# Layer 1's weight pieces loaded two jobs ahead, and the top-k selections scan squared signs in place of an equality pass

**Profile.** How to read it: one execution, slowest core, us unless ns; L and a number is a source line. 1 busy time by engine, 2 the same in 40 slices (tenths; PEclk the granted TensorE clock), 3 DMA queues, 4 the chain that set the end, 5 groups by cost and what they waited for, 6 DMA issues and landing times.

```text
span 1291.5 us, 19427 instructions
## 1 busy us (share of the span) xinstructions
PE 1269.8 (98%) x6746; PEld 1089.2 (84%) x6746; DVE 814.7 (63%) x1587; ACT 594.9 (46%) x1173; POOL 509.6 (39%) x690
## 2 busy tenths in 40 slices
PE   9999999999999999999999999999899999999997
PEld 8888889999998888888888887887789998888885
DVE  7444545555556736546888789989878776344233
ACT  8422145454454214213355566684666664134222
POOL 1631044554546633333410523232566657432200
PEclk9999999999999999999999999999999999999999
DMA  6232432121112432322321323243222212431123
GB/s 211 76 114 82 123 114 67 49 74 50 57 33 66 131 98 82 98 72 80 110 67 42 98 85 104 89 128 99 92 82 83 74 43 73 139 106 41 50 65 90
DMA packets 94640, 111.16 MB, mean 86 GB/s; under 512 B 10193, under 2 KB 56529, under 8 KB 94545
## 3 DMA queue, kind: packets, MB, share of 16 engines
q1 hardware_dynamic: 94544, 109.92, 27.6%
HBM read 78.96 MB, written 27.79 MB: 83 GB/s over the span
## 4 chain that ended last, share of the span: by engine, by line
PE 79%; DVE 13%; ACT 5%; issue 2%; POOL 0%; DVEq 0%; POOLq 0%; ACTq 0%
PE psum L2050 22%; PE psum L2051 22%; PE psum L2052 22%; PE psum L2288 5%; ACT psum L1560 4%; DVE gz L1945 3%; PE psum L2272 3%; DVE act_lo L1673 2%; PE psum L2256 2%; DVE p L1681 1%; DVE psum L1682 1%; PE psum L2114 1%; DVE bits_u L1961 1%; DVE cs L2000 1%; DVE bits_u L1953 1%
## 5 line engine op out<-in xcount | busy, mean ns | idle before, releaser
L2050 PE MATMUL psum<-act_hi,ring_lo 128*128 128x512 f32 x640 | 251.6, 393 | 2.6 <-POOL ring_lo L1401 1.6
L2052 PE MATMUL psum<-act_hi,ring_hi 128*128 128x512 f32 x640 | 249.3, 390 | 0.0
L2051 PE MATMUL psum<-act_lo,ring_hi 128*128 128x512 f32 x640 | 249.2, 389 | 0.0
L1398 POOL CAST ring_hi<-raw 128x512 fp32r<-128x512 f32 x120 | 81.6, 680 | 347.6 <-DMA raw<-in_dsa_w_in 176.5
L2050 PE MATMUL psum<-ring_hi,act_lo 128*128 128x512 f32 x432 | 170.0, 394 | 2.2 <-POOL ring_lo L1401 2.2
L2051 PE MATMUL psum<-ring_lo,act_hi 128*128 128x512 f32 x432 | 169.0, 391 | 0.0
L2052 PE MATMUL psum<-ring_hi,act_hi 128*128 128x512 f32 x432 | 168.9, 391 | 0.0
L1401 POOL TENSOR_TENSOR ring_lo<-raw,ring_hi 128x512 fp32r<-128x512 f32 x120 | 161.8, 1348 | 9.7
L1673 DVE TENSOR_TENSOR act_lo<-psum,act_hi 128x512 fp32r<-128x512 f32 (+2 forms) x228 | 124.9, 574 | 57.6 <-ACT act_hi L1463 31.2
L2050 PEld LDWEIGHTS psum<-act_hi,ring_lo 128*128 128x128 f32 x640 | 120.2, 188 | 28.5 <-POOL ring_lo L1401 2.1
L2052 PEld LDWEIGHTS psum<-act_hi,ring_hi 128*128 128x128 f32 x640 | 120.2, 188 | 25.5
(11 more groups left out here) (313 smaller groups left out, 2554.4 us busy)
## 6 DMA issues: line engine op xcount, KB each, us to landing
raw<-in_dsa_w_in SPq DMA_DIRECT2D x48, 256.0 KB, 3.1
gz<-z_scratch SPq DMA_DIRECT2D x16, 512.0 KB, 3.4
raw<-in_ple_w_gate SPq DMA_DIRECT2D x32, 256.0 KB, 3.1
raw<-in_mla_w_in SPq DMA_DIRECT2D x19, 256.0 KB, 3.0
xr<-in_x_t SPq DMA_DIRECT2D x16, 256.0 KB, 6.1
z_scratch<-gz SPq DMA_DIRECT2D x16, 256.0 KB, 2.1
raw<-in_mla_w_out SPq DMA_DIRECT2D x16, 256.0 KB, 3.0
p<-in_x_t SPq DMA_DIRECT2D x16, 256.0 KB, 3.0
```

Of the source, the lines that this page charges most:

```text
L1398: last = nc.gpsimd.tensor_copy(dst, src[:, c0:c0 + cols])
L2050: nc.tensor.matmul(dst, lhs(1), rhs(0), start=start, stop=False)
L2051: nc.tensor.matmul(dst, lhs(0), rhs(1), start=False, stop=False)
L2052: return nc.tensor.matmul(dst, lhs(0), rhs(0), start=False, stop=stop)
```

**Old kernel.**

| quantity | value |
|---|---|
| median of 3 runs | 1292.39 us (1291.6 to 1292.79) |
| the profiled execution, its own time | 1293.26 us |
| its span in the profile | 1291.5 us |
| PE busy | 1269.8 us (98%) |
| PEld busy | 1089.2 us (84%) |
| DVE busy | 814.7 us (63%) |
| ACT busy | 594.9 us (46%) |
| POOL busy | 509.6 us (39%) |
| mean granted clock of TensorE | 0.998 |

**Task.**

```python
def rmsnorm(x, g):
    y = x * rsqrt(mean(x * x, axis=-1, keepdims=True) + NORM_EPS)
    return y * g

# DEPTH = 2: layer 0 uses the MLA branch, layer 1 the DSA branch
for i in range(DEPTH):
    h = rmsnorm(x, norm_in[i])
    y = mla_branch(h, ...) if i % 2 == 0 else dsa_branch(h, ...)
    x = x + y
    gate = sigmoid(rmsnorm(x, ple_norm[i]) @ ple_w_gate[i])
    x = x + (p[i] @ ple_w_proj[i]) * gate
return rmsnorm(x, final_norm)

# the DSA branch: SEQ 1024, D_MODEL 1024, 8 heads of 128, 2 kv heads, 8 index heads of 64
q, k, v, qi, ki, wi, z = split(h @ w_in)          # z is 1024 wide
q, k, qi, ki = rope(q), rope(k), rope(qi), rope(ki)
# for each block of 128 queries
logits = einsum('bqhd,bkd->bqhk', qi, ki) * 64 ** -0.5
score = einsum('bqhk,bqh->bqk', relu(logits), wi * 8 ** -0.5)
score = where(causal, score, -inf)
_, idx = top_k(score, 256)                        # ties: the lowest index first
o = softmax(q @ k[idx] * 128 ** -0.5 where valid) @ v[idx]
return (o * silu(z)) @ w_out
```

**Modification.** The change has three parts. The weight pieces of the chunks that follow the two q chunks and the first gate chunk of layer 1 are requested two jobs ahead (job 0 asks for pieces 0, 1 and 2, job j for piece j + 2). Gate job 5 takes two rounds of the search instead of one; the last step of the search goes with gate job 7, and the selections with gate jobs 8 to 13, where they went with 8, and 9 to 14. In a selection ACT, after the pass of signs with its sum (L1570), squares the signs into a buffer of their own; DVE has no equality pass any more and scans the squares, adding -1 at each key, in place. The new semaphore `apart` tells DVE that the squares are there.

```diff
--- before.py
+++ after.py
@@ -54,7 +54,7 @@
 SEARCH = [2, 3, 4, 5, 6, 7]
 ACT_TILES = [5, 6, 7]
 KV_EARLY = 3
-TWO_ROUNDS = (1, 3)
+TWO_ROUNDS = (1, 3, 5)
 MASKS = [0, 1, 4, 5, 2, 3, 6, 7]
 SELECT = [6, 4, 7, 3, 5, 2]
 TWO_PI = 2 * np.pi
@@ -99,7 +99,7 @@
...
 
 
 class Step:
@@ -167,9 +167,9 @@
             return None
         return split_at[g - RAW_SLOTS if g - RAW_SLOTS >= KD else g % RAW_SLOTS]
 
-    def ahead(chunk, job):
-
-        for d in ([0, 1] if job == 0 else [job + 1] if job + 1 < KD else []):
+    def ahead(chunk, job, lead=1):
+
+        for d in (range(lead + 1) if job == 0 else [job + lead] if job + lead < KD else []):
             w(chunk, d)
 
     def small_piece(kind, res, k, **kw):
@@ -253,7 +253,7 @@
         for job in range(8):
             st = search_begin() if lay else None
             if prefetch:
-                ahead(next_chunk(lay, i), job)
+                ahead(next_chunk(lay, i), job, 1 + lay)
             slot = job % 2
             if lay == 0:
                 proj(lay, i, job, ["zr"], {"zr": 1, "zs": 1, "z_st%d" % slot: 1}, slot=slot, base=base)
@@ -818,7 +818,7 @@
             search()
     for i in (3, 4):
         for t in range(T):
-            ahead(next_chunk(1, i), t)
+            ahead(next_chunk(1, i), t, 2)
             slot = t % 2
             st = search_begin()
             rope_job(1, i, t, slot, extra_inc={"st%d" % slot: 1}, base=(i - 3) * CW, st_before=now["st%d" % slot])
@@ -837,7 +837,7 @@
     first_q = {}
 
     after_bits = [("last_step", {"thr": 1}, {})]
-    after_bits += [("sel", {"found": 1, "sgn": 1}, {"t": t, "side_free": max(0, j - 1)}) for j, t in enumerate(SELECT)]
+    after_bits += [("sel", {"found": 1, "sgn": 1, "apart": 1}, {"t": t, "side_free": max(0, j - 1)}) for j, t in enumerate(SELECT)]
     k_ready, v_ready, early, p0_stored = {}, {}, [], []
 
     def v_prep(g, ld, act_free):
@@ -848,7 +848,7 @@
     def z_extra(k):
         if k in TWO_ROUNDS:
             search()
-        if not bits and 8 <= k < 14 and after_bits:
+        if not bits and 7 <= k < 14 and after_bits:
             kind, incs, kw = after_bits.pop(0)
             add(kind, incs, **kw)
             if kw.get("t") in order[:2]:
@@ -867,8 +867,6 @@
             for qb in order[:2]:
                 ps = att["n"] % 3
                 early.append((0, qb, e_step(s_step(1, 0, qb, max(first_q["ready"], k_ready[0]), first=True, mask=mask_made[qb])), ps))
-            kind, incs, kw = after_bits.pop(0)
-            add(kind, incs, **kw)
             p0_stored.extend(gate_free[j] for j in range(2))
     ld = t2_load("q", 0, ("b_full", now["b_full"]))
     k0 = add("k0_load", {"k0_ld": 1}, stored=q_stored)
@@ -1145,6 +1143,9 @@
             if s.n["lay"] == 1 and s.n["base"] and s.n["job"] == 7:
                 return xr[:, 59 * P:63 * P]
             return (gz, p0)[s.n["lay"]][:, s.n["slot"] * CW:(s.n["slot"] + 1) * CW]
+
+        def order_at(t):
+            return (cs if t >= 5 else gz)[:, 0:(t + 1) * P]
 
         def side_at(t):
 
@@ -1569,6 +1570,8 @@
                         act_e.wait_ge(sem["found"], n["side_free"])
                     nc.scalar.activation(side_at(t), score_at(t), ACT.Sign, bias=u_cand.bitcast(F32)[:, i:i + 1],
                                          scale=-1.0, accum_out=cnt[:, i:i + 1]).then_inc(sem["sgn"], 1)
+                    act_e.wait_ge(sem["sgn"], s.after["sgn"])
+                    nc.scalar.activation(order_at(t), side_at(t), ACT.Square).then_inc(sem["apart"], 1)
                 elif k == "proj":
                     name, b = n["name"], s.banks[0]
                     if name == "z":
@@ -1992,16 +1995,13 @@
 
                     t = n["t"]
                     i, keys = SEARCH.index(t), (t + 1) * P
-                    thr = u_cand.bitcast(F32)[:, i:i + 1]
-                    eq, order = gz[:, 0:keys], (gz[:, CW:CW + keys] if t == FULL else cs[:, 0:keys])
-                    if s.before["found"]:
-                        dve.wait_ge(sem["found"], s.before["found"])
-                    linked(nc.vector.tensor_scalar(eq, score_at(t), thr, None, ALU.is_equal))
-                    linked(nc.vector.tensor_tensor_scan(order, eq, eq, float(2 * keys - 4 * TOPK), ALU.add, ALU.add))
-                    dve.wait_ge(sem["sgn"], s.after["sgn"])
-                    linked(nc.vector.scalar_tensor_tensor(need[:, i:i + 1], order[:, keys - 1:keys], 0.5, cnt[:, i:i + 1],
-                                                          ALU.mult, ALU.add))
-                    nc.vector.scalar_tensor_tensor(score_at(t), order, need[:, i:i + 1], side_at(t), ALU.is_le,
+                    order = order_at(t)
+                    dve.wait_ge(sem["apart"], s.after["apart"])
+                    linked(nc.vector.tensor_tensor_scan(order, order, minus_one.to_broadcast([P, keys]), float(2 * TOPK - keys),
+                                                        ALU.add, ALU.add))
+                    linked(nc.vector.scalar_tensor_tensor(need[:, i:i + 1], cnt[:, i:i + 1], order[:, keys - 1:keys],
+                                                          minus_half[:, 0:1], ALU.subtract, ALU.mult))
+                    nc.vector.scalar_tensor_tensor(score_at(t), order, need[:, i:i + 1], side_at(t), ALU.is_ge,
                                                    ALU.is_gt).then_inc(sem["found"], 1)
                 elif k == "S":
                     ps, keys = n["ps"], (n["qb"] + 1) * P
```

More of the change, by code:

```diff
@@ L101 @@
               "xadd", "sg", "pp", "relu", "sc", "nb", "ex", "pn", "og", "stage", "trig",
-              "consts", "ones", "strip", "xsq", "xacc", "tok_ms", "tok_rs", "dg_hi", "dg_lo", "rb", "zr", "gr", "xt", "xsum", "mk", "vcopy", "found", "thr", "sgn", "widx", "w_hi", "w0", "fk", "tally", "cand", "pool_chain", "dve_chain", "fin", "k_low"]
+              "consts", "ones", "strip", "xsq", "xacc", "tok_ms", "tok_rs", "dg_hi", "dg_lo", "rb", "zr", "gr", "xt", "xsum", "mk", "apart", "vcopy", "found", "thr", "sgn", "widx", "w_hi", "w0", "fk", "tally", "cand", "pool_chain", "dve_chain", "fin", "k_low"]
 class Step:
```

**After the run.** The kernel now needs 1.1% more time.

The kernel with the change took 1305.81 us (1305.09 to 1308.18, 4 runs) against 1292.31 us before: 13.5 us slower, a ratio of 1.0108 with a 95% interval of 1.0091 to 1.0126. The profiled execution took 1305.31 us, with a span of 1303.5 us, 12.0 us more than the span before.

The account below looks back on a forecast made before the run. The prediction took DVE, waiting on ACT, to set the pace between gate jobs 8 and 14; 9.6 us for five selections and 3.6 us for the sixth made +13.2 us, and it forecast 1305.0 us, range 1298 to 1311.

Parts of the forecast that it names:

- DVE, and not PE, sets the end of this stretch: Between gate jobs 8 and 14 DVE sets the pace; PE waits 1.8 us for a gate job's bank at 916.8 us.
- each wait is a SiLU, the signs, their sum and a square in series: Before each scan DVE waits 2.7 us for ACT, against a 0.76 us equality pass: 1.9 us more, five times, 9.6 us.
- Its sum: On DVE's chain: 9.6 us for five selections plus 3.6 us for the sixth, +13.2 us, with little coming back behind.
- the sixth selection: Moves ahead of PE's bank wait: about 2.0 us of ACT, 0.9 us scan, 0.7 us rest, 3.6 us.
- the earlier weight pieces give nothing by themselves: They can remove PE's 3.8 us of waits for split pieces, but PE then only arrives sooner where it waits for DVE.
- a second round of the search in gate job 5 leaves the chain of rounds as long as it was: The extra search round in gate job 5 leaves the serial chain of rounds at its old length.
- The other side: ACT finishes signs and squares while DVE is busy; DVE about 2 us shorter, weight pieces' gain counts: 1289 us; faster by over 0.2%: 0.08.

**Why the prediction was right.**

**The main cause.** The change made DVE wait for ACT in every selection, in a stretch where DVE set the pace. DVE's six waits add up to 14.3 us in the changed kernel, 1.9 to 2.9 us each, in place of equality passes that took 0.76 us on average. With nothing changed but ACT's signs and squares placed one selection earlier in its program, five of the six waits went, and the kernel took 1295.55 us instead of 1305.81 us: 10.3 us of the 13.5 us lost. With the new selection put alone into the kernel before, it took 9.6 us more.

**The prediction said that DVE, and not PE, sets the end of this stretch, in spite of PE's 98%: right.** PE waited only 1.8 us for a gate bank there before, but that was a wait with no slack behind it. Take as DVE's chain the time from the last gate row that it scales ahead of the search's last step to the scaling of gate job 14, whose bank PE waits for. It grew by 11.4 us (34.85 to 46.25 us), PE stood 11.4 and 3.5 us, and nothing came back behind: from the scaling of gate job 15 to the end of the span it is 367.5 us before and 367.8 us after.

**It said that each wait is a SiLU, the signs, their sum and a square in series, 2.7 us for the average selection: right.** It took the square to last as long as the signs, which nearly holds (0.95 against 1.03 us for 896 keys). For the first five selections it had 13.3 us of waits; with the new selection alone they measured 12.5 us.

**Its sum was +13.2 us: right in total, in part by luck, as two errors cancelled.** The chain grew by 11.4 us, not 13.2 us: 14.3 us of waits, less 3.8 us of equality passes, plus 1.8 us for the sixth selection's own passes, plus 0.7 us for one more gate row scaled inside it, less 2.1 us that the prediction didn't have, and 0.5 us of gaps and longer passes. The 2.1 us are 1.5 us of DVE's small steps of 128x1, which took 2.6 us in five selections before (two of them 1.1 us each) and 0.22 us each after, and 0.6 us of five scans, 8.8 us in place of 9.4 us. All of the long ones overlapped a splitting of a weight piece by POOL before (the last section has the rows), so this is hardly a gain of the new form. The other error is a term that the sum put at nothing without a word, TensorE's clock. After its long idle PE ran at 0.50 of full speed, the lower of its two levels (1.2 of 2.4 GHz), until about 931 us; its matmuls of 512 columns started 0.43 us apart there instead of 0.23 us, and the time from gate job 14's scaling to job 15's grew from 7.95 to 10.16 us, by 2.2 us. So of the 12.0 us between the two spans 9.5 us are gate job 14's later bank (the chain's 11.4 us less the 1.9 us by which it began earlier in this profile), 2.2 us the clock and 0.3 us the rest. Of the 1.9 us, 1.7 us are taken as the profiled execution's own before, which also took 0.95 us more than the median.

**It said that the earlier weight pieces give nothing by themselves: right that they bring no gain, wrong that they cost nothing.** Alone they took away both of PE's waits for pieces (3.8 us) and made its wait for the gate bank 4.5 us instead of 1.8 us. The kernel was then 2.3 us slower (ratio 1.0009 to 1.0027), not equal: behind the longer wait the granted clock was 0.55 for 3.7 us, and gate job 15's bank was scaled 9.5 us after job 14's, 1.6 us more than before. In the kernel before, PE's idle time (5.6 us against 4.5 us) had been in three pieces, with the clock at full speed throughout. That the clock makes the whole difference is not shown: it is read from these rows and from the mean clock of the runs (0.995 to 0.997 with the pieces alone, 0.998 as the median before). No run held the clock up, and the two profiled executions took 1293.18 and 1293.26 us, nearly the same, where the medians differ by 2.3 us.

**It said that a second round of the search in gate job 5 leaves the chain of rounds as long as it was: in line with the runs.** DVE scaled the last gate row ahead of the search's last step at 879.85 us with the new places alone (this round, and the last step and selections one gate job earlier) and at 879.55 us with the new selection alone, which has the old places. The new places alone cost 4.3 us: the chain was 2.8 us longer, by the sixth selection and one gate row more, and the clock fell again. The three parts alone add up to 2.3 + 9.6 + 4.3 = 16.2 us, more than the 13.5 us together. Each pays for the slow clock by itself (1.6, about 1.9 and 2.4 us between jobs 14 and 15) and the whole change only once (2.2 us), which would be 3.7 us; against that the chain of the whole change is 1.4 us longer than the two chains add up to, mostly as only there the sixth selection's wait of 1.9 us lies in it.

**The other side, 1289 us if ACT gets ahead of DVE.** It did not come about, and the kernel in which ACT takes signs and squares one selection earlier shows that it was too hopeful: 1295.55 us. There the chain was 35.9 us, 1.0 us longer than before. The first wait of 2.7 us and the sixth selection with its gate row (2.5 us) took back about what the equality passes (3.8 us) and the small steps and scans (1.6 us) gave, two of the passes that mark the keys (L2004 before) took 1.4 us more between them while POOL split a weight piece, and the slow clock came on top (10.09 us between jobs 14 and 15 in place of 7.95 us).

**What to carry to other kernels.**

A busy share of 98% doesn't make an engine the one that sets the pace. Look for a short wait of it that sits at the end of a long chain of another engine: what is added to that chain then counts nearly in full (11.4 us on the chain, 12.0 us of span here), and what is saved on the busy engine ahead of it only lengthens the wait. Before a pass is moved to an idle engine, write down what stands ahead of it in that engine's program and when that is released. An idle engine that must first finish a step fed by the waiting engine is no help, and issuing the work one step earlier can be worth more than the pass itself (10.3 us here, against 3.8 us of equality passes). Removing small waits of PE ahead of a fixed meeting point gathers them into one long one, and with the long one here the granted clock fell, in a kernel that was 2.3 us slower for it.

**What the runs showed of the hardware that was not expected.**

The granted clock of TensorE fell to its lower level in the long waits of 11.4 and 6.5 us, but also after shorter ones: after PE stood 4.5 us (weight pieces alone), 3.3 us with 1.0 us six matmuls ahead (new places alone), and 2.7 us with 2.8 us six matmuls ahead (signs and squares one selection earlier). It was still at 1.00 after 1.8 us (before), after 2.3 us (new selection alone, ahead of its wait of 6.5 us) and after the 2.8 us just named. It was back at 1.00 some 3 to 5 us after PE had resumed full work, and the time between gate jobs 14 and 15 was 1.6 to 2.4 us longer each time. The Trainium skill, "TensorE: Matmul & The Clock Gate", section "What's actually happening", says that the clock gate has two settings, chosen by how busy PE has been of late; these rows agree. The same page, section "Wait — 56ns, not 53.3ns?", gives 426.7 ns from start to start for 512 columns at the lower level, and the trace shows 0.43 us.

The same small operation of DVE (128x1, L2002) took 0.16 us three times and 1.07 us twice in the selections before, and 0.22 us in all six after. Both long ones ended within 0.02 us of a POOL pass that split a weight piece (L1401), which was long too, 2.35 and 2.08 us instead of 1.3 us:

```profile
895.24 2.35 POOL L1401 TENSOR_TENSOR ring_lo<-raw,ring_hi 128x512 fp32r<-128x512 f32 x1
896.53 1.07 DVE L2002 SCALAR_TENSOR_TENSOR small<-cs,small 128x1 f32<-128x1 f32 x1
906.80 2.08 POOL L1401 TENSOR_TENSOR ring_lo<-raw,ring_hi 128x512 fp32r<-128x512 f32 x1
907.82 1.07 DVE L2002 SCALAR_TENSOR_TENSOR small<-cs,small 128x1 f32<-128x1 f32 x1
```

With the new places alone these small steps took 0.16 to 0.39 us, and other passes of DVE that overlapped POOL's splitting were long instead: a scan of 1024 keys took 3.27 us instead of 2.29 us, and the pass that marks the keys of a selection (L2004 before, L2002 in this kernel) 2.15 us instead of 1.02 us for 768 keys:

```profile
910.11 2.15 DVE L2002 SCALAR_TENSOR_TENSOR xr<-cs,small,xr 128x768 f32<-128x768 f32 x1
910.15 1.30 POOL L1399 TENSOR_TENSOR ring_lo<-raw,ring_hi 128x512 fp32r<-128x512 f32 x1
```

In the changed kernel one of the two splittings, at 913.1 to 915.1 us, fell into a wait of DVE for ACT. That DVE and POOL hold each other up is read from these overlaps; no run moved POOL's passes alone.
